# Leaving the zero state out of the first chunk of a chunked delta-rule kernel, and its last state update out of the last chunk

## The edit

In block 0 the first chunk of each head no longer multiplies keys and queries with the state: `y` is made from `vr` as it stands, the new state and the output are copies of the products, and ScalarE makes no `o1`. In block 3 the last chunk of each head makes no new state, and the state isn't kept. The state is no longer set to zero at the start, nor copied to `s_cur` in block 0. Semaphores that lost some of their increments are counted anew by `read_steps` and `state_steps`; in block 0 the first `r_ready` of a head, for which GpSimd's `decays` waits, is now the one of chunk t = 1.

```diff
+def read_steps(n1, t):
+    return (n1 - 1) * NT + t + 1 - min(n1, H)
+
+def state_steps(n1, t):
+    return (n1 - 1) * NT + t + 1 - max(0, n1 - 1 - (NB - 1) * H)
...
 # GpSimd
-            pool.memset(s_all[:, :, :], 0.0).then_inc(zeroed, 1)
...
                 if not last:
                     pool.wait_ge(dec_done, n1)
-                    pool.wait_ge(r_ready, (n1 - 1) * NT + 1)
+                    pool.wait_ge(r_ready, read_steps(n1, 0 if n1 > H else 1))
                     decays(h + 1, n1 + 1)
...
 # ScalarE
-                    act.wait_ge(qs_done, n4 + (t + 1))
-                    act.activation(o1_sb[:, t % 2, :], bank[2][:, 0:P], ACT.Copy, scale=sc[:, EGC, t:t + 1]
-                                   ).then_inc(o1_ready, 1)
+                    if t or n1 > H:
+                        act.wait_ge(qs_done, read_steps(n1, t))
+                        act.activation(o1_sb[:, t % 2, :], bank[2][:, 0:P], ACT.Copy, scale=sc[:, EGC, t:t + 1]
+                                       ).then_inc(o1_ready, 1)
...
 # VectorE
-                copy(s_cur[:, 0, :], s_all[:, hh, :]).then_inc(s0_ready, 1)
+                if b:
+                    dve.wait_ge(s_kept, n1 - H)
+                    copy(s_cur[:, 0, :], s_all[:, hh, :]).then_inc(s0_ready, 1)
...
                 for t in range(NT):
-                    dve.wait_ge(ks_done, n4 + (t + 1))
-                    dve.scalar_tensor_tensor(r_sb[:, :], bank[5][:, 0:P], negc[:, t:t + 1], vr[:, t, :], ALU.mult, ALU.add
-                                             ).then_inc(r_ready, 1)
+                    if b or t:
+                        dve.wait_ge(ks_done, read_steps(n1, t))
+                        dve.scalar_tensor_tensor(r_sb[:, :], bank[5][:, 0:P], negc[:, t:t + 1], vr[:, t, :], ALU.mult, ALU.add
+                                                 ).then_inc(r_ready, 1)
                     if t != 2:
                         fill(1)
...
+                    if b + 1 < NB or t + 1 < NT:
+                        dve.wait_ge(ds_done, state_steps(n1, t))
+                        if b or t:
+                            ins = dve.scalar_tensor_tensor(s_cur[:, (t + 1) % 2, :], s_cur[:, t % 2, :], sc[:, EGL, t:t + 1], bank[6][:, 0:P],
+                                                           ALU.mult, ALU.add)
+                        else:
+                            ins = copy(s_cur[:, 1, :], bank[6][:, 0:P])
+                        ins.then_inc(s_ready, 1)
                     dve.wait_ge(ay_done, n4 + (t + 1))
...
+                    if b or t:
+                        dve.wait_ge(o1_ready, read_steps(n1, t))
+                        ins = dve.tensor_tensor(o_sb[:, t, :], bank[7][:, 0:P], o1_sb[:, t % 2, :], ALU.add)
+                    else:
+                        ins = copy(o_sb[:, 0, :], bank[7][:, 0:P])
+                    ins.then_inc(o_ready, 1)
...
-                dve.wait_ge(s_ready, n4 + NT)
-                ch.inc(copy(s_all[:, hh, :], s_cur[:, 0, :]))
+                if b + 1 < NB:
+                    dve.wait_ge(s_ready, state_steps(n1, NT - 1))
+                    copy(s_all[:, hh, :], s_cur[:, 0, :]).then_inc(s_kept, 1)
...
 # TensorE
+                    if b or t:
...
+                        pe.matmul(bank[5][:, 0:P], k[:, c], s_cur[:, t % 2, :], start=True, stop=True).then_inc(ks_done, 1)
...
+                        pe.matmul(bank[2][:, 0:P], q[:, c], s_cur[:, t % 2, :], start=True, stop=True).then_inc(qs_done, 1)
                     fill(2 if t else 3)
...
+                    if b or t:
+                        pe.wait_ge(r_ready, read_steps(n1, t))
+                        first_rows = r_sb[:, :]
+                    else:
+                        pe.wait_ge(vr_ready, n1)
+                        first_rows = vr[:, 0, :]
+                    pe.matmul(bank[5][:, 0:P], tt[:, t, :], first_rows, start=True, stop=True).then_inc(y_done, 1)
...
+                    if b + 1 < NB or t + 1 < NT:
+                        pe.matmul(bank[6][:, 0:P], kd[:, t, :], y_sb[:, t % 2, :], start=True, stop=True).then_inc(ds_done, 1)
```

More of the change, by code:

```diff
@@ L309, in build_program @@
         s0_ready = sem("s0_ready")
+        s_kept = sem("s_kept")
         ks_done = sem("ks_done")
@@ L357, in build_program @@
         act_pro = sem("act_pro")
-        DVE_PRO, DVE_HEAD, DVE_PROJ, ACT_PRO = 12, 20, 10, 3
+        DVE_PRO, DVE_HEAD, DVE_PROJ, ACT_PRO = 12, 19, 10, 3
         def after(eng, s, n):
@@ L398, in _ @@
             pool.memset(qbd[:, :, :], 0.0).then_inc(zeroed, 1)
-            pool.memset(s_all[:, :, :], 0.0).then_inc(zeroed, 1)
             pool.memset(hist[:, :, :, :], 0.0).then_inc(zeroed, 1)
             pool.memset(half[:, :], -0.5).then_inc(zeroed, 1)
-            pool.wait_ge(zeroed, 6)
+            pool.wait_ge(zeroed, 5)
             def low_part(n):
@@ L525, in _ @@
             act.wait_ge(const_in, 16 * 4)
-            act.wait_ge(zeroed, 6)
+            act.wait_ge(zeroed, 5)
             act.activation(nea[:, :], db[:, 0, :], ACT.Exp).then_inc(const_ready, 1)
@@ L818, in _ @@
         def _(dve):
-            dve.wait_ge(zeroed, 6)
+            dve.wait_ge(zeroed, 5)
             def copy(dst, src):
@@ L1055, in head @@
                 for t in range(NT):
-                    dve.wait_ge(ks_done, n4 + (t + 1))
-                    dve.scalar_tensor_tensor(r_sb[:, :], bank[5][:, 0:P], negc[:, t:t + 1], vr[:, t, :], ALU.mult, ALU.add
-                                             ).then_inc(r_ready, 1)
+                    if b or t:
+                        dve.wait_ge(ks_done, read_steps(n1, t))
+                        dve.scalar_tensor_tensor(r_sb[:, :], bank[5][:, 0:P], negc[:, t:t + 1], vr[:, t, :], ALU.mult, ALU.add
+                                                 ).then_inc(r_ready, 1)
                     if t != 2:
                         fill(1)
[L1061 to L1064, removed]
-                    dve.wait_ge(ay_done, n4 + (t + 1))
-                    dve.wait_ge(o1_ready, n4 + (t + 1))
-                    dve.tensor_tensor(o_sb[:, t, :], bank[7][:, 0:P], o1_sb[:, t % 2, :], ALU.add).then_inc(o_ready, 1)
+                    if t:
+                        dve.wait_ge(s_ready, state_steps(n1, t - 1))
+                    elif b:
+                        dve.wait_ge(s0_ready, n1 - H)
+                    if b + 1 < NB or t + 1 < NT:
[6 more added lines that the diff above has]
+                        ins.then_inc(s_ready, 1)
+                    dve.wait_ge(ay_done, n4 + (t + 1))
+                    if b or t:
[4 more added lines that the diff above has]
+                    ins.then_inc(o_ready, 1)
                     if t == 0:
@@ L1419, in head @@
                     c = slice(t * P, (t + 1) * P)
[L1420 to L1426, removed]
+                    if b or t:
+                        if t:
+                            pe.wait_ge(s_ready, state_steps(n1, t - 1))
+                        else:
+                            pe.wait_ge(s0_ready, n1 - H)
+                        pe.matmul(bank[5][:, 0:P], k[:, c], s_cur[:, t % 2, :], start=True, stop=True).then_inc(ks_done, 1)
+                        if t:
+                            after(pe, o1_ready, read_steps(n1, t - 1))
+                        else:
+                            pe.wait_ge(ssq_ready[0], n1)
+                        pe.matmul(bank[2][:, 0:P], q[:, c], s_cur[:, t % 2, :], start=True, stop=True).then_inc(qs_done, 1)
                     fill(2 if t else 3)
-                    pe.wait_ge(r_ready, n4 + (t + 1))
                     if t == 0:
                         pe.wait_ge(full_ready, n1)
-                    pe.matmul(bank[5][:, 0:P], tt[:, t, :], r_sb[:, :], start=True, stop=True).then_inc(y_done, 1)
+                    if b or t:
+                        pe.wait_ge(r_ready, read_steps(n1, t))
+                        first_rows = r_sb[:, :]
+                    else:
+                        pe.wait_ge(vr_ready, n1)
+                        first_rows = vr[:, 0, :]
+                    pe.matmul(bank[5][:, 0:P], tt[:, t, :], first_rows, start=True, stop=True).then_inc(y_done, 1)
                     if t == 2:
@@ L1435, in head @@
                     pe.wait_ge(y_ready, n4 + (t + 1))
-                    pe.matmul(bank[6][:, 0:P], kd[:, t, :], y_sb[:, t % 2, :], start=True, stop=True).then_inc(ds_done, 1)
+                    if b + 1 < NB or t + 1 < NT:
+                        pe.matmul(bank[6][:, 0:P], kd[:, t, :], y_sb[:, t % 2, :], start=True, stop=True).then_inc(ds_done, 1)
                     if t:
@@ L1443, in head @@
                 fill(99)
-                pe.wait_ge(o1_ready, n4 + NT)
+                pe.wait_ge(o1_ready, read_steps(n1, NT - 1))
                 pe.wait_ge(pv_read[1], n1)
@@ L1452, in _ @@
             pe.wait_ge(const_in, 16 * 4)
-            pe.wait_ge(zeroed, 6)
+            pe.wait_ge(zeroed, 5)
             for k in range(5):
```

## The computation

```python
def hybrid_layer(x, ...):
    h = rms_norm(x, norm_w)
    z = h @ w_in
    (qa, ka, va, b_a, a_a, za, qb, kb, vb, zb, gate_a, gate_b) = jnp.split(z, SPLIT_POINTS, axis=-1)
    ...
    oa = gated_delta_rule(qa, ka, va, g, beta)          # 8 heads of 128
    oa = rms_norm(oa, gdn_norm_w) * jax.nn.silu(za...)
    ob = swa_sink_attention(qb, kb, vb, attn_sinks, pos_bias)
    ...
    return x + merged @ w_out

def gated_delta_rule(q, k, v, g, beta):
    ...
    def step(state, inp):
        u_i, w_i, qk_i, qg_i, kd_i, gl_i = inp
        v_new = u_i - jnp.einsum('bhcd,bhde->bhce', w_i, state)
        o_i = jnp.einsum('bhcd,bhde->bhce', qg_i, state) + jnp.einsum('bhij,bhje->bhie', qk_i, v_new)
        state = state * jnp.exp(gl_i)[..., None, None] + jnp.einsum('bhcd,bhce->bhde', kd_i, v_new)
        return state, o_i

    s0 = jnp.zeros((B, H, dk, dv), f32)
    _, o = lax.scan(step, s0, (u, w, qk, qg, kd, g_last))
```

## The kernel as it stood

| | |
|---|---|
| median of 3 runs | 2762.26 us (2761.41 to 2763.84) |
| the profiled execution, its own time | 2763.31 us |
| its span in the trace | 2761.2 us |
| TensorE (PE) busy | 2722.1 us, 99% |
| VectorE (DVE) busy | 1400.4 us, 51% |
| ScalarE (ACT) busy | 981.4 us, 36% |
| GpSimd (POOL) busy | 408.7 us, 15% |
| mean granted TensorE clock | 0.999 of full speed |
| chain that ended last, by engine | PE 93%, DVE 3%, DMA 1%, POOL 1%, issue 1% |

### Its profile

How to read it: one execution, slowest core, us unless ns; L and a number is a source line. 1 busy time by engine, 2 the same in 40 slices (tenths; PEclk the granted TensorE clock), 3 DMA queues, 4 the chain that set the end, 5 groups by cost and what they waited for, 6 DMA issues and landing times.

```text
span 2761.2 us, 50479 instructions
## 1 busy us (share of the span) xinstructions
PE 2722.1 (99%) x19888; PEld 2305.2 (83%) x19888; DVE 1400.4 (51%) x3529; ACT 981.4 (36%) x3165; POOL 408.7 (15%) x240
## 2 busy tenths in 40 slices
PE   7999999999999999999999999999999999999998
PEld 6888888888888888888888888888888888888887
DVE  5677777323266666622236666661224666665012
ACT  4554555432244444421114444442112444434101
POOL 4333333343210101000000011000000011000000
PEclk9999999999999999999999999999999999999999
DMA  7554445688643233345563333325555333333564
GB/s 259 188 183 157 169 172 185 228 281 295 253 143 127 99 121 125 125 180 209 190 222 120 110 123 124 116 106 203 210 192 209 123 110 125 123 114 108 184 227 168
DMA packets 79577, 463.08 MB, mean 168 GB/s; under 512 B 13296, under 2 KB 17392, under 8 KB 31856
## 3 DMA queue, kind: packets, MB, share of 16 engines
q1 hardware_dynamic: 65808, 430.47, 43.7%
q10 hardware_dynamic: 13536, 29.40, 3.0%
HBM read 356.02 MB, written 103.81 MB: 167 GB/s over the span
## 4 chain that ended last, share of the span: by engine, by line
PE 93%; DVE 3%; DMA 1%; POOL 1%; issue 1%; ACT 0%; ACTq 0%; DVEq 0%; SPq 0%; POOLq 0%
PE bank L1214 23%; PE bank L1216 23%; PE bank L1215 23%; PE bank L1347 5%; PE bank L1331 3%; PE bank L1314 2%; PE bank L1393 1%; PE bank L1431 1%; PE bank L1302 1%; PE bank L1436 1%; PE bank L1385 1%; PE bank L1378 1%; PE bank L1370 1%; PE bank L1439 1%; PE bank L1426 1%; PE bank L1421 1%
## 5 line engine op out<-in xcount | busy, mean ns | idle before, releaser
L1214 PE MATMUL bank<-hT_hi,w_sl 128*128 128x512 f32 x2144 | 885.9, 413 | 0.7 <-ACT hT_hi L516 0.7
L1216 PE MATMUL bank<-hT_hi,w_sl 128*128 128x512 f32 x2144 | 838.9, 391 | 0.0
L1215 PE MATMUL bank<-hT_lo,w_sl 128*128 128x512 f32 x2144 | 836.7, 390 | 0.0
L1216 PEld LDWEIGHTS bank<-hT_hi,w_sl 128*128 128x128 f32 x2144 | 402.4, 188 | 88.1
L1214 PEld LDWEIGHTS bank<-hT_hi,w_sl 128*128 128x128 f32 x2144 | 403.9, 188 | 72.7 <-ACT hT_hi L516 0.9
L1215 PEld LDWEIGHTS bank<-hT_lo,w_sl 128*128 128x128 f32 x2144 | 404.6, 189 | 66.3 <-issue 0.7
L408 POOL TENSOR_TENSOR w_sl<-w_raw,w_sl 128x1024 fp32r<-128x1024 f32 x91 | 222.0, 2444 | 399.4 <-ACT w_sl L485 399.4
L927 DVE SCALAR_TENSOR_TENSOR area<-zraw,stc,area 128x512 f32<-128x512 f32 x288 | 220.3, 765 | 4.2
L1347 PE MATMUL bank<-area 64*64 64x128 f32 (+1 forms) x3072 | 197.9, 245 | 1.1 <-issue 0.6
L822 DVE TENSOR_SCALAR area<-bank 128x128 f32<-128x128 f32 (+1 forms) x320 | 101.4, 317 | 154.8 <-PE bank L1347 114.5
L1063 DVE SCALAR_TENSOR_TENSOR s_cur<-s_cur,scs,bank 128x128 f32<-128x128 f32 x128 | 44.5, 348 | 240.8 <-PE bank L1436 240.8
(11 more groups left out here) (212 smaller groups left out, 4534.5 us busy)
## 6 DMA issues: line engine op xcount, KB each, us to landing
w_sl<-saved_w SPq DMA_DIRECT2D x273, 1024.0 KB, 4.8
saved_w<-w_sl SPq DMA_DIRECT2D x91, 1024.0 KB, 4.9
w_raw<-in_w_tiles SPq DMA_DIRECT2D x91, 512.0 KB, 5.9
area<-in_x ACTq DMA_DIRECT2D x4, 2048.0 KB, 9.2
area<-in_x ACTq DMA_DIRECT2D x14, 512.0 KB, 7.5
out_y<-area ACTq DMA_DIRECT2D x3, 2048.0 KB, 7.3
bias_sb<-in_bias ACTq DMA_DIRECT2D x32, 128.0 KB, 2.2
out_y<-area ACTq DMA_DIRECT2D x4, 512.0 KB, 2.9
```

Source lines behind the costliest of these rows:

```text
L1214: pe.matmul(dst, a_hi, b_hi, start=first, stop=False)
L1215: pe.matmul(dst, a_hi, b_lo, start=False, stop=False)
L1216: return pe.matmul(dst, a_lo, b_hi, start=False, stop=last)
```

## Expected

The prediction took TensorE, busy 99% of the span, to bound the kernel. Added waits of 13.6 us less 5.3 us of dropped products made 8.3 us slower: 2770.5 us, between 2763 and 2774.

## Measured

Run time stayed within half a per cent, up by 0.19%.

The change made the kernel 0.19% slower: 2767.47 us against 2762.24 us (medians of 15 runs each), ratio 1.0019, 95% interval 1.0011 to 1.0027. That interval is 3.0 to 7.5 us.

The account below looks back on a forecast made before the run.

Parts of the forecast that it names:

- TensorE's stream sets the end, and 24 products are worth 5.3 us: Blocks 0 and 3: TensorE bounds the kernel; 24 dropped products at 0.22 us each shorten the end by 5.3 us.
- The split moves by 1.9 us: GpSimd, block 0: behind later decay rows the weight split ends at about 117.3 rather than 115.36, 1.9 us later.
- All of the 1.9 us go to the end, 13.6 us in seven heads: Block 0: VectorE's quotient falls into the split, TensorE waits 1.9 us more in each of 7 heads, 13.6 us.
- VectorE's dropped work is mostly hidden, and so counts for nothing: The VectorE and ScalarE work that goes is mostly hidden behind fillers; no gain was counted for it.
- The sum was 8.3 us: Whole kernel: 13.6 us of added waits less 5.3 us of dropped products, 8.3 us slower.
- The other side: Block 0: VectorE's quotient precedes the moved split, no wait grows, 5.3 us gained, 2757 us; faster by over 0.2%: chance 0.14.
- VectorE being kept out while GpSimd works on SBUF: Block 0: reading of VectorE's sum over only 4 columns, which took 0.56 us and ended with the split.

## Looking back

### Why the prediction was right in its cause and too high in its size

The change was forecast to make the kernel 8.3 us slower; the medians differ by 5.2 us. The main cause of the measured loss is the order on GpSimd. In seven heads of block 0 (the eighth builds no decay rows for a successor) a weight split moved by 1.9 us into VectorE's softmax quotient, which is a sum over 4 columns, a reciprocal and a multiplication of the probabilities. The multiplication then took 2.60 us instead of 0.69, and TensorE waited 1.78 us instead of 0.29 for the rows that VectorE makes next. Moving that order alone, in the kernel before, cost 0.43% (2774.56 us against 2763.81); taking the split out of the quotient and leaving all else of the change made it 0.34% faster than the kernel before (2753.71 us).

- **TensorE's stream sets the end, and 24 products are worth 5.3 us: right.** The traces show 0.46 us per head for the two products in block 0 and 0.22 for the one in block 3, 5.4 us in all. With GpSimd's order put back, the trimmed kernel took 0.9971 of the time before (0.9960 to 0.9983); the sum of the products and the shorter waits of its trace, 6.5 us, is a ratio of 0.9976, inside that.
- **The split moves by 1.9 us: right.** It was forecast to end at 117.3 us and ended at 117.27, after 115.36 before.
- **All of the 1.9 us go to the end, 13.6 us in seven heads: too high.** This is the step that failed. The prediction took VectorE's whole quotient to stand behind the split. In the trace, the sum over 4 columns ran just as the decay rows ended and the split began (0.15 us, where it took 0.56 before), and the reciprocal ran while the split ran. Only the multiplication was held up, and it ended 0.55 us after the split, where the kernel before needed another 0.96 us from the split's end to the end of that multiplication (115.36 to 116.32). So 0.4 us of the shift were won back: the wait grew by 1.78 - 0.29 = 1.49 us, and 7 x 1.49 = 10.4 us.
- **VectorE's dropped work is mostly hidden, and so counts for nothing: a gain of 1.1 us was left out.** In block 0 VectorE no longer copies the state at the start of a head, which took 0.13 us of its stream, and TensorE waits there for VectorE's matrices before it can transpose them (L1427, L1400 before): this wait fell from 6.1 to 5.0 us over the 8 heads. It was 5.2 and 5.1 us in the two other kernels without the copy, with the decay rows put back early or the split put off, and 6.5 in the kernel before with late decay rows, where the copy stayed. No run took out the copy alone.
- **The sum was 8.3 us; with the measured terms it is 10.4 - 5.4 - 1.1 = 3.9 us.** The medians differ by 5.2, within an interval of 3.0 to 7.5. The rest isn't settled. The late order alone cost 10.8 us and the trimming with the old order gained 8.6, but with intervals of 8.3 to 15.2 and 4.7 to 11.1 us; the clock, below, is a candidate.
- **The other side, that VectorE gets its quotient in ahead of the split and no wait grows,** came true for two of the quotient's three steps, or nearly so, but not for the one that is long.

The prediction read the rows as VectorE being kept out while GpSimd works on SBUF. That was too broad: part of what is held can be read from the operands. The state update and the output sum, which read one operand from PSUM, took their usual 0.35 and 0.28 us while GpSimd was at work on the decay rows, and also during the split in the kernel before. The reciprocal, with one SBUF input, ran inside the split in 0.18; the multiplication, with two SBUF inputs, was held. A single SBUF tile as input doesn't always save an instruction: the first tap of the convolution, which multiplies one such tile by a column of scalars in 0.48 us, took 2.35 us beside a split in the kernel before (at 89.12 us) and 2.34 and 2.68 in the kernel after. The Trainium skill, page "SBUF — State Buffer", section "Who interferes with whom", says that a VectorE instruction with two SBUF inputs contends with a GpSimd instruction that reads SBUF, and one with a single SBUF input, outside the two-port modes, doesn't; this trace agrees (2.60 us against 0.69, and 0.18 for the reciprocal). Whether the tap ran in such a mode no run here shows.

### What to carry to other kernels

Work that is dropped may have been a signal for someone else. When a semaphore loses its first increment, ask what each engine that waited on it will now do later, and what stands behind that in its program order: here 5.4 us of products went, and a wait moved to the next increment cost 10.4. Keep GpSimd's long SBUF work out of the stretch in which VectorE makes what TensorE waits for next. The split put behind those rows did as well as the split at its old place (2753.71 and 2755.19 us; their intervals overlap, so neither is shown to be faster).

### What the runs showed that was not expected

After two of the seven waits of 1.78 us, in the profiled execution of after, TensorE's clock was at its lower level, 1.2 GHz instead of 2.4, for a while: a filler product took 0.63 us instead of 0.39, and the mean granted clock was 0.85 of full speed over 342 to 352 us and 0.83 over 404 to 414. In head 5 the step from chunk 2's product for `y` to chunk 3's was 6.01 us, against 4.43 in head 0 at the full clock: 1.6 us for one such stretch. In the kernel before with only the decay rows put late, the clock fell after the first of its seven waits of 1.9 us (0.50 over 122 to 124 us). In the two trimmed kernels with the wait gone or short the stretches of 342 to 352 and 404 to 414 us show 1.00. Low stretches aren't peculiar to these waits, though: over 20 to 30 us the clock was 0.83 in this execution and in those of all three experiments, and 1.00 in that of the kernel before. The first of the two stretches had a second effect. Timeline of after, head 4:

```profile
348.72 0.61 PE L1467 MATMUL bank<-r_sb,area 128*128 128x128 f32 x2 [1.78 <-DVE r_sb L1071]
...
350.41 0.63 PE L1242 MATMUL bank<-hT_lo,w_sl 128*128 128x512 f32 x1
...
353.16 2.68 DVE L934 TENSOR_SCALAR area<-zraw,stc 128x512 f32<-128x512 f32 x1
353.18 2.38 POOL L418 TENSOR_TENSOR w_sl<-w_raw,w_sl 128x1024 fp32r<-128x1024 f32 x1 [5.99 <-ACT w_sl L495]
...
356.16 0.49 PE L1467 MATMUL bank<-r_sb,area 128*128 128x128 f32 x2 [1.23 <-DVE r_sb L1071]
```

With the products slow, VectorE reached its first convolution tap (L934, usually 0.48 us) just as the next split began; the tap took 2.68 us and chunk 3's rows were late by 1.23. That is the eighth wait in the total of 13.7 us. This execution was 3.3 us above the median of its kernel. That the clock and this wait make up that difference is argued, not shown.
